# Gated units run matrix by matrix, with the first routing's weights in a second ring

## The diff under test

- The products of the gated units of blocks 1 to 3 run matrix by matrix (three blocks with one matrix, then the next) where they ran block by block (gate and value of one block, then the next).
- ScalarE writes each of the twelve results to a buffer of its own (`half_out`, over the place of V and QT, which are used later); before it wrote the gates alone to two buffers, and VectorE read the values from PSUM. VectorE makes the six sums behind all twelve products. The woven list grows by six steps.
- The first pair of pieces of `w_glu` stays in the ring for blocks 1 to 3, and isn't loaded a second time.
- The first routing's four pieces of `peer_w_q` go through two other buffers, in the place of the V ring, which is not yet in use.

In the diff, the `@@` lines give the place.

```diff
--- before.py
+++ after.py
@@ -185,11 +185,14 @@
         vidx = place(TB * SLOTS).bitcast(U32)
         gates = place(TB * SLOTS)
         KT = place(KC * T)
+        V_AT = here[0]
         V = place(TB * D)
         sgm = [arena[:, here[0] + HALF * q:here[0] + HALF * (q + 1)] for q in range(2)]
         QT = place(KC * TH)
         hTh = place(KC * TH)
 
+        half_out = {(n0, g, tb): arena[:, V_AT + ((2 * n0 + g) * (TB - 1) + tb - 1) * HALF:V_AT + ((2 * n0 + g) * (TB - 1) + tb) * HALF]
+                    for n0 in range(2) for g in range(2) for tb in range(1, TB)}
         glu_w = [arena[:, g * KC * HALF:(g + 1) * KC * HALF] for g in range(2)]
         dyn = here[0]
 
@@ -233,7 +236,7 @@
             "const_set", "dve_step", "pool_step", "act_step", "xT_in", "h_in", "par_in", "win_in0", "win_in1", "b_in", "c_in", "d_in",
             "u_full", "u_copied", "dg_set", "bpow_set", "bnat_set", "cnat_set", "decay_set", "bt_full", "bt_copied", "k_full", "m_set",
             "x_full", "x_read", "scan_done", "prods_set", "y_full", "y_taken", "sin_done", "trig_set", "w_in0", "w_in1", "lin_full", "lin_free",
-            "gate_sig", "glu_w_in", "ln_in", "lnp_free", "var_set", "std_set", "h_set", "out_done", "tri_set", "k_in", "ple_in",
+            "gate_sig", "glu_w_in", "front_in0", "front_in1", "ln_in", "lnp_free", "var_set", "std_set", "h_set", "out_done", "tri_set", "k_in", "ple_in",
             "scores_full", "scores_read", "gap_set", "gap_exp", "fidx_set", "idx_set", "vidx_set", "routed", "u_used", "v_used",
             "hot_set", "gelu_set", "part_set", "part_turned", "turned_set", "spot_set",
             "ffn_read", "z_full", "z_exp", "soft_set", "sum_full", "weights_set", "o_full", "o_copied")}
@@ -256,11 +259,11 @@
         ROUTE_NO = {key: n for n, key in enumerate(ROUTES)}
 
         def glu_pieces(n0):
-            return [piece(a["w_glu"], g * D + n0 * HALF) for g in range(2)]
-
-        W = {"glu": glu_pieces(0), ("pq", 0, 0): pieces(a["peer_w_q"][0:D, :], 4)}
-        for n0 in range(2):
-            W["glu", n0] = glu_pieces(n0)
+            return [piece(a["w_glu"], g * D + n0 * HALF) for g in (1, 0)]
+
+        FRONT = [("front", m) for m in range(4)]
+        W = {("glu", n0): glu_pieces(n0) for n0 in range(2)}
+        W["pq", 0, 0] = FRONT
         for i in (1, 2):
             W["pq", 0, i] = pieces(a["peer_w_q"][0:D, :], 4)
         for hf in range(2):
@@ -299,7 +302,7 @@
         STEPS_PLE = NORM + TURN_OVER + PRODUCTS
         STEPS_PLE_BLOCK = 1 + 1 + 2
         UNITS = [(n0, tb) for n0 in range(2) for tb in range(1, TB)]
-        STEPS_FIRST = [1 + STEPS_ROUTE[1], 2 * len(UNITS) + 1 + 1 + STEPS_ROUTE[1], NORM + TURN_OVER + STEPS_ROUTE[2]]
+        STEPS_FIRST = [1 + STEPS_ROUTE[1], 3 * len(UNITS) + 1 + 1 + STEPS_ROUTE[1], NORM + TURN_OVER + STEPS_ROUTE[2]]
         STEPS_BETWEEN = STEPS_PLE + NORM + 2 * TURN_OVER + 3 * PRODUCTS + ATTENTION + PRODUCTS + NORM + TURN_OVER + STEPS_ROUTE[2]
 
         def weave(groups, group, steps, filler, lag, late=0):
@@ -445,10 +448,19 @@
 
             def columns(key, src, m, n, c0=0, cols=TH):
 
-                linear(key, [(w_at(n % WSLOTS, k, m * P, (m + 1) * P), src[:, k * TH + c0:k * TH + c0 + cols]) for k in range(KC)], cols)
+                linear(key, [(w_of(n, k, m * P, (m + 1) * P), src[:, k * TH + c0:k * TH + c0 + cols]) for k in range(KC)], cols)
+
+            def w_of(n, k, c0=0, c1=HALF):
+                if n in FRONT:
+                    o = RING * D + (n[1] % 2 * KC + k) * HALF
+                    return arena[:, o + c0:o + c1]
+                return w_at(n % WSLOTS, k, c0, c1)
 
             def have(n):
-                pe.wait_ge(s[f"w_in{n % WSLOTS}"], 16 * (n // WSLOTS + 1))
+                if n in FRONT:
+                    pe.wait_ge(s[f"front_in{n[1] % 2}"], 16 * (n[1] // 2 + 1))
+                else:
+                    pe.wait_ge(s[f"w_in{n % WSLOTS}"], 16 * (n // WSLOTS + 1))
 
             def used(n):
                 FREE_AT[n] = len(TILE)
@@ -683,24 +695,28 @@
             for n0 in range(2):
                 if n0 == 1:
                     pe.wait_ge(s["glu_w_in"], 32)
-                for g in (1, 0):
+                for j, g in enumerate((1, 0)):
                     if n0 == 0:
-                        have(W["glu"][g])
-                        glu("glu", n0, 0, g, lambda k: w_at(W["glu"][g] % WSLOTS, k))
-                        used(W["glu"][g])
+                        n = W["glu", 0][j]
+                        have(n)
+                        glu("glu", n0, 0, g, lambda k: w_of(n, k))
                     else:
                         glu("glu", n0, 0, g, lambda k: glu_w[g][:, k * HALF:(k + 1) * HALF])
 
             def first_route(i):
                 if i == 1:
-                    for n0, tb in UNITS:
-                        for g in (1, 0):
-                            n = W["glu", n0][g]
+                    copied()
+                    for n0 in range(2):
+                        for j, g in enumerate((1, 0)):
+                            n = W["glu", n0][j]
                             have(n)
-                            glu("glu", n0, tb, g, lambda k: w_at(n % WSLOTS, k))
-                            if tb == TB - 1:
-                                used(n)
-                            yield
+                            for tb in range(1, TB):
+                                glu("glu", n0, tb, g, lambda k: w_of(n, k))
+                                if tb == TB - 1:
+                                    used(n)
+                                yield
+                    for _ in UNITS:
+                        yield
                 for _ in range(len(ROUTES[0, i]) if i else 0):
                     yield
                 yield from turn_over(("mix", 0), i // 2, h, 0, ROUTES[0, i])
@@ -937,9 +953,15 @@
 
             def first_route(i):
                 if i == 1:
-                    for n, (n0, tb) in enumerate(UNITS):
-                        yield
-                        gate(("glu", n0, tb, 1), sgm[n % 2], n)
+                    for n0 in range(2):
+                        for g in (1, 0):
+                            for tb in range(1, TB):
+                                t = TILE["glu", n0, tb, g]
+                                act.wait_ge(s["lin_full"], t + 1)
+                                act.activation(half_out[n0, g, tb], bank(BANK[t]),
+                                               ACT.Sigmoid if g else ACT.Copy).then_inc(s["lin_free"], 1)
+                                yield
+                    for _ in UNITS:
                         yield
                 if i > 0:
                     for tb in ROUTES[0, i]:
@@ -1406,12 +1428,15 @@
 
             def first_route(i):
                 if i == 1:
-                    for n, (n0, tb) in enumerate(UNITS):
+                    yield from nothing(2 * len(UNITS))
+                    for n0, tb in UNITS:
+                        dve.wait_ge(s["lin_free"], TILE["glu", n0, tb, 0] + 1)
+                        sg = half_out[n0, 1, tb]
+                        tt(sg, sg, half_out[n0, 0, tb], ALU.mult)
+                        step.settle()
+                        stt(hb(tb, n0), hb(tb, n0), ALPHA, sg, ALU.mult, ALU.add)
                         yield
-                        gated(("glu", n0, tb, 0), sgm[n % 2], tb, n0, ALPHA)
-                        if n0 == 1 and tb == TB - 1:
-                            dve.wait_ge(s["lin_free"], TILE["glu", n0, tb, 0] + 1)
-                        yield
+                    step.settle()
                 if i > 0:
                     for tb in ROUTES[0, i]:
                         layer_norm(("mix", 0), [tb], h, 0, tb == TB - 1)
@@ -1624,6 +1649,14 @@
                 c0 = g * D + HALF
                 sp.dma_start(glu_w[g].rearrange("p (k n) -> p k n", k=KC),
                              a["w_glu"][:, c0:c0 + HALF].rearrange("(k p) n -> p k n", p=P)).then_inc(s["glu_w_in"], 16)
+
+            for m in range(4):
+                if m >= 2:
+                    sp.wait_ge(s["lin_full"], FREE_AT[FRONT[m - 2]])
+                o = RING * D + m % 2 * KC * HALF
+                sp.dma_start(arena[:, o:o + KC * HALF].rearrange("p (k n) -> p k n", k=KC),
+                             a["peer_w_q"][0:D, m * HALF:(m + 1) * HALF].rearrange("(k p) n -> p k n", p=P)).then_inc(
+                                 s[f"front_in{m % 2}"], 16)
 
             also = {W["pq", 0, 2][1]: [(load_ln, 1)]}
             for hf in range(2):
```

## The computation

```python
# layer 0, end of the mixer: y is (512, 1024)
y = gelu(y)
val, gate = split(y @ w_glu, 2)          # w_glu: 1024 x 2048
h = layer_norm(ALPHA * h + val * sigmoid(gate))
# expert network, in every layer
q = h @ w_q                              # 1024 x 2048, 8 heads
s1, s2 = q1 @ k1.T, q2 @ k2.T            # 128 keys each
idx, gates = top-16 of the pairs of top-16 of s1 and top-16 of s2, softmax
act = einsum('td,thkd->thk', h, u_tab[idx])       # 16 x 8 rows of U per token
ffn = einsum('thk,thkd->td', gates * gelu(act), v_tab[idx])
h = layer_norm(ALPHA * h + ffn)
h = h + sigmoid(h @ ple_gate) * (p @ ple_w)
# layer 1: mixer is stick-breaking attention over K, V = layer_norm(h) @ w_kv
```

## Baseline

| | |
|---|---|
| time, median of 3 | 3435.16 us (3428.56 to 3443.35) |
| profiled execution, its own time | 3428.53 us |
| its span | 3426.8 us |
| mean granted TensorE clock | 0.841 of full speed |
| busy, share of the span | PE 69%, DVE 60%, ACT 21%, POOL 67% |
| DMA over the span | 353 GB/s, 1210 MB |
| chain that ended last | POOL 31%, PE 23%, DMA 21%, DVE 12%, issue 12% |

### Profiler output for the unedited kernel

The page is one execution under the profiler, slowest core; times in us unless marked ns, Lnnn a source line. Parts: engine busy times, 40 slices in busy tenths (PEclk is TensorE's granted clock), DMA queues, the critical chain, the costliest instruction groups (busy, mean ns, idle before and its releaser), DMA issues.

```text
span 3426.8 us, 28270 instructions
## 1 busy us (share of the span) xinstructions
PE 2363.7 (69%) x9392; PEld 997.2 (29%) x9392; DVE 2054.7 (60%) x4418; ACT 703.2 (21%) x1943; POOL 2291.2 (67%) x2135
## 2 busy tenths in 40 slices
PE   7575767567755589667864589787774657655676
PEld 4554323113311035323520135554340011100111
DVE  8937456757894563455896563444698464445441
ACT  4440011111111121561110021563110011101111
POOL 6301476777777776677777776665777777777763
PEclk9787888789877789888977889898896878888888
DMA  3044699999999999999999999997998999999995
GB/s 113 1 160 164 242 397 406 371 402 406 407 348 404 409 402 404 404 378 398 405 376 354 410 391 403 375 339 285 406 405 324 409 404 405 407 409 410 409 390 196
DMA packets 365873, 1210.22 MB, mean 353 GB/s; under 512 B 34976, under 2 KB 44704, under 8 KB 365728
## 3 DMA queue, kind: packets, MB, share of 16 engines
q0 software_dynamic: 294912, 1073.87, 80.5%
q1 hardware_dynamic: 70240, 132.44, 10.4%
q10 hardware_dynamic: 576, 2.10, 0.2%
HBM read 1206.18 MB, written 2.10 MB: 353 GB/s over the span
## 4 chain that ended last, share of the span: by engine, by line
POOL 31%; PE 23%; DMA 21%; DVE 12%; issue 12%; ACT 1%; SPq 0%; POOLq 0%; DVEq 0%
POOL arena L1538 30%; DMA arena<-in_peer_v,arena 17%; PE ps L439 11%; PE ps L672 7%; DVE arena L1390 3%; DMA arena<-in_peer_u,arena 3%; PE ps L593 2%; PE ps L345 2%; DVE arena L964 2%; DMA wring<-in_w_glu 1%; DVE arena L1223 1%; DVE arena L1235 1%; POOL arena L1486 1%; DMA wring<-in_w_kv 1%; DVE arena L1225 1%
## 5 line engine op out<-in xcount | busy, mean ns | idle before, releaser
L1390 DVE CUSTOM_DVE_ANT_0 arena<-arena,h 128x1024 f32<-128x1024 f32 x1024 | 1236.5, 1225 | 970.5 <-DMA arena<-in_peer_u,arena 955.7
L672 PE MATMUL ps<-arena 128*32 128x512 f32 x4096 | 1258.0, 773 | 739.4 <-DMA arena<-in_peer_v,arena 642.8
L1538 POOL DMA_INDIRECT arena<-in_peer_u,arena x1024 | 1097.2, 1071 | 517.0 <-issue 305.5
L1538 POOL DMA_INDIRECT arena<-in_peer_v,arena x1024 | 1099.7, 1074 | 484.0 <-issue 271.1
L672 PEld LDWEIGHTS ps<-arena 128*32 128x32 f32 x4096 | 209.4, 123 | 1658.3 <-DMA arena<-in_peer_v,arena 1050.8
L931 ACT ACTIVATE arena<-hot,arena 128x32 f32<-128x32 f32 x1024 | 243.1, 310 | 646.5 <-PE ps L672 645.5
L439 PE MATMUL ps<-arena,wring 128*128 128x256 f32 (+1 forms) x1792 | 362.3, 360 | 11.8 <-issue 9.9
L439 PE MATMUL ps<-wring,arena 128*128 128x512 f32 x736 | 333.7, 611 | 37.5 <-DMA wring<-in_w_glu 24.8
L439 PEld LDWEIGHTS ps<-arena,wring 128*128 128x128 f32 x1792 | 306.2, 196 | 104.5 <-issue 70.5
L799 ACT COPY arena<-ps 128x256 f32<-128x256 f32 (+2 forms) x152 | 63.2, 429 | 738.5 <-PE ps L439 663.1
L439 PEld LDWEIGHTS ps<-wring,arena 128*128 128x128 f32 x736 | 141.7, 196 | 231.1 <-issue 195.2
(11 more groups left out here) (163 smaller groups left out, 1846.1 us busy)
## 6 DMA issues: line engine op xcount, KB each, us to landing
wring<-in_peer_w_q SPq DMA_DIRECT2D x20, 2048.0 KB, 19.6
arena<-in_peer_u,arena POOLq DMA_INDIRECT x1024, 9.3
arena<-in_peer_v,arena POOLq DMA_INDIRECT x1024, 9.3
wring<-in_ple_gate SPq DMA_DIRECT2D x8, 2048.0 KB, 18.9
wring<-in_w_kv SPq DMA_DIRECT2D x8, 2048.0 KB, 18.9
wring<-in_w_glu SPq DMA_DIRECT2D x6, 2048.0 KB, 9.0
wring<-in_w_q SPq DMA_DIRECT2D x4, 2048.0 KB, 20.4
wring<-in_w_o SPq DMA_DIRECT2D x4, 2048.0 KB, 19.0
```

The lines of the kernel that those rows point to most:

```text
L672: i = pe.matmul(ps[CHUNK * r:CHUNK * r + CHUNK, 6 + n0, :], spot[q], v_ring[q][:, n0 * HALF:(n0 + 1) * HALF], start=(g == 0), stop=(g == G ...
L1390: dve.tensor_tensor_reduce(u_ring[q], u_ring[q], hb(b % TB), 1.0, 0.0, ALU.mult, ALU.add, actv[k % 2][:, n % CHUNK:n % CHUNK + 1]).then_in ...
L1538: pool.indirect_dma_start(ring[n % RING], None, table, bass.IndirectOffsetOnAxis(index[:, c:c + 1], 0)).then_inc(landed[n % RING], 16)
```

## Expected

The prediction took the end to be set by how early the stretch begins in which gathers fill the DMA. Its terms, -24 -3 +2 +1, about -25 to -27 us, took 3435.2 to 3409 us, range 3396 to 3426.

## Measured

The edit saved 0.81% of the run time.

| | before | changed |
|---|---|---|
| time, median of 4 | 3439.26 us (3428.56 to 3444.47) | 3409.81 us (3407.08 to 3413.07) |
| ratio | | 0.9919, 95% interval 0.989 to 0.9948 |
| profiled execution, its own time | 3428.53 us | 3407.18 us |
| its span | 3426.8 us | 3405.4 us |
| DMA, MB moved | 1210.22 | 1206.02 |

The kernel is 0.8% faster. The medians differ by 29 us, the two profiled executions by 21 us. The median before has risen from 3435.16 us by a fourth run, of 3444.47 us.

What follows compares the result with a forecast made beforehand.

Steps and rivals of the forecast that it cites:

- The sum as written: Start of the gather phase: weight wait gone -24, gathers running ahead -3, wait for copies +2, denser second routing +1 us.
- the second reading: Between 380 and 420 us the DMA misses 10.4 MB, or 26 us at 404 GB/s, agreeing with the gain.
- first term: Blocks 1 to 3's gated products: the 24.3 us wait for the second pair of gate weights goes, nearly all.
- The small terms: Around the twelve products: gathers running ahead -3, wait for all copies +2, denser second routing +1 us in the sum.
- the wait for all copies before the first product: A new wait at the start of the twelve products, costing 1 to 2 us.
- 22 us of products: Freeing each matrix after three products of 7.3 us gives the next load 22 us to hide behind.
- The gathers that run ahead: Block 0's dot products no longer stop at each unit for TensorE, so gathers run ahead, worth up to 5 us.
- The denser second routing: Layer norm and second routing begin some four groups later, end in the same group, denser on VectorE: 0 to 4 us.
- the strongest way to a slower kernel: Second routing not ready for block 1's gathers, which pause some 40 us: 3453 us; slower by over 0.5% had chance 0.05.
- Loads of the first routing: The first routing's own loads were hidden and stay so; no size was given.

## Review

### Why the prediction was right

**The main cause.** The kernel before lost its time in one wait: after the first six products of the gated units TensorE stood still for 24.8 us, until the second pair of gate weights had landed. ScalarE's next sigmoid waited for the product behind it (40.5 us), VectorE's next sum for that sigmoid (35.1 us), and GpSimd, which gathers the rows of U and V, for a buffer of its U ring, which only VectorE's dot products free (34.6 us). So the gathers, which fill the DMA for most of the rest of the kernel, stopped. The change releases each weight slot after its own three products and so hides that load. Two runs show that this is the whole of the gain, as far as can be measured. With the block-by-block order and the late release put back alone, and all other parts of the change kept, the kernel took 3434.45 us, ratio to the kernel before 1.0006 (0.9995 to 1.0017). With the wait alone taken out of the kernel before (the second half's units reading the first pair's weights, the same bytes loaded), it took 3407.81 us, ratio 0.9919 (0.9902 to 0.9935); the change itself gave 3409.81 us and 0.9919 (0.989 to 0.9948).

**The forecast size.** The prediction was 3409 us, 26 below the 3435.2 us of the kernel before. The difference between the profiled executions is 21.4 us, that of the medians 29 us (18 to 38 by the interval of the ratio), and the lead of the gathers settles at about 23 us. That the forecast time was met to 1 us is in part luck, as the median before had risen by 4 us when the change was measured. The sum as written, -24 -3 +2 +1, is -24 and gives 3411; 3409 leans on the second reading, 26 us for what the DMA missed between 380 and 420 us. Its first term held: TensorE's stretch shrank by 27.5 us (112.7 to 85.2); 24.8 of them are the wait and 2.7 the products themselves, 87.9 to 85.2 us (see the last section). The second reading took the whole dip for regained, and 169 GB/s were left in it between 400 and 420 us; summed from 320 to 440 us the DMA misses 25.8 us of work where it missed 44.6, 18.8 less. The small terms came to about nothing together, as the wait alone taken out gave the same ratio as the whole change: the wait for all copies before the first product took 0.6 us, where 1 to 2 were forecast, and the other two are told below.

**Three products are enough to hide a load.** The prediction set 22 us of products against a load of about the same length. The changed kernel issues the pieces at 352.1 us and 21 us later, and they land 17.8 and 19.1 us after issue, behind three products that take 20.6 us together. TensorE shows no idle time between the twelve products, but the margin is only about 1.5 to 3 us. The Trainium skill, in the page "DMA: Bandwidth & Descriptors", section "Rules for kernel authors", advises to issue a DMA early, to compute, and to wait for its semaphore late. The trace agrees: the same two loads cost 24.8 us when issued together at 369.4 us, and nothing when issued as each slot came free. Two slots alone gave no overlap, since both were held by the same stage.

**The gathers that run ahead.** The prediction gave up to 5 us, 3 in its sum, to VectorE no longer stopping at each unit. The mechanism is there (from 340 to 360 us the DMA moved 352 GB/s for 290, and the 41st U gather starts at 390.1 instead of 421.8 us), but it is worth about nothing. The U ring is then full, while no V row has been fetched yet; GpSimd stands still from 391 us for 19.7 us. With the six sums put back between the products the kernel took 3411.1 us, ratio 0.994 (0.9918 to 0.9962), against 3409.81 us and 0.9919 (0.989 to 0.9948), and block 1's first gather came 2 us later. The prediction overlooked that ScalarE's gelu of the first 32 dot products stands in its list behind the copies of eleven of the twelve products, and that VectorE's next dot product waits for it (20.1 us), so that a faster front only reaches the next stop earlier. TensorE's sums of V stand behind the products too, but no gather is held up by them here: GpSimd's first wait of over 1.5 us for them ends at 508.9 us before and at 548.0 us after the change.

**The denser second routing.** The prediction charged up to 4 us for it, 1 in its sum, and named as the strongest way to a slower kernel that block 1's gathers might wait some 40 us for it (3453 us; with the rest of its sum 40 us give 3449). They don't: they start 23.4 us earlier. The lead is even larger there than at the first V gather (11.6 us). Most of that growth is, by this account, an order of loads. Before, the next two weight pieces (2 MB each, 10.4 us together at 404 GB/s) were issued at 437.9 us, into the full DMA; now they are issued at 393.3 us and 21 us later, partly into the gap. This part is worked out from the issues and bytes; no run isolates it. It fits that with the wait alone taken out, where both pieces were issued at 413.6 us into the full DMA, the lead grew only from 24.4 to 24.8 us.

**Loads of the first routing.** The prediction said that they were hidden and would stay so. Without the second ring, and with the first pair of gate weights loaded twice, the kernel took 3409.33 us, ratio 0.9946 (0.9928 to 0.9964). The second load falls at 281 us, before the first gather. The intervals leave room for a difference of some us to the change, but the kernel before with the wait alone taken out has no second ring either and reached 0.9919. So the second ring, and the 4 MB that the DMA no longer moves, are worth nothing measurable here.

**What is left.** The stretch is now set by TensorE's 85.2 us of products, up to the eleventh, through the gelu that stands behind their copies. With the last three of the twelve cut to an eighth of their terms the products ended 18 us earlier, the stop of the gathers shrank from 19.7 to 4.0 us, and the kernel took 3398.85 us, 11 us less (6 by the ratios to the kernel before). What the DMA misses from 320 to 440 us fell from 25.8 to 16.1 us, by 9.7, and not by the 18. The same count fits every run: the profiled execution is shorter than that of the kernel before by 21.4 us with the change, 24.0 with the wait alone taken out and 27.6 with the last products cut, and the DMA misses 18.8, 23.8 and 28.5 us less. In the other three runs the two differ by at most 5 us.

### What to carry to other kernels

A ring of two weight slots hides no load if one stage holds both slots to its end: order the work so that one slot comes free while the other still has more work than a load takes, and read that load's time from the trace under the traffic it will meet. Look in the chain of waits for a wait for a large load at the start of a stage that fills the DMA. What the DMA missed there wasn't made up here: a lead of 20 to 25 us at block 1 was still there 2700 us later. Its worth is near the DMA's missing bytes, which need not be the time of the engine that stood still. Whether freeing a third engine helps depends on what stands behind the same products in the in-order lists of the others: here that was ScalarE's gelu, and the freedom was worth nothing that could be measured.

### What the runs showed of the hardware

The wait also cost TensorE its clock. Windows of the kernel before, around the end of the wait at 394 us:

```profile
core 0: us, PE busy (x) PEld busy (x) DVE busy (x) ACT busy (x) POOL busy (x), PEclk, DMA share, GB/s
372.00:394.00 22.00, 0.00 (x0) 0.00 (x0) 4.05 (x8) 0.00 (x0) 6.22 (x5) 0.50 0.97 373
394.00:396.00 2.00, 1.87 (x3) 0.84 (x4) 0.00 (x0) 0.00 (x0) 0.00 (x0) 0.50 0.00 0
396.00:398.00 2.00, 2.00 (x4) 0.97 (x3) 0.00 (x0) 0.00 (x0) 0.00 (x0) 0.50 0.00 0
398.00:400.00 2.00, 2.00 (x5) 0.77 (x5) 0.00 (x0) 0.00 (x0) 0.00 (x0) 0.79 0.00 0
400.00:410.00 10.00, 10.00 (x25) 4.50 (x24) 0.00 (x0) 0.00 (x0) 0.00 (x0) 1.00 0.00 0
```

And the changed kernel in the same stretch:

```profile
394.00:396.00 2.00, 2.00 (x6) 0.87 (x5) 0.00 (x0) 0.00 (x0) 0.00 (x0) 1.00 1.03 412
396.00:398.00 2.00, 2.00 (x6) 0.95 (x5) 0.00 (x0) 0.00 (x0) 0.00 (x0) 1.00 1.02 394
```

After 22 us without work the granted clock is 0.50 (the 1.2 GHz level), stays there until 398 us and is back at 1.00 (2.4 GHz) from 400 us on, 4 to 6 us into the products. With no wait between them it stays at 1.00. Of the groups between 320 and 440 us, the 192 matmuls take 87.9 us (mean 621 ns) before and 85.2 us (607 ns) after, so the second cold start cost 2.7 us. The Trainium skill, "TensorE: Matmul & The Clock Gate", section "What's actually happening", says that an idle TensorE falls to 1.2 GHz and that sustained work brings it to 2.4 GHz; the trace agrees.

Also unexpected was how long a weight piece takes in this phase. The two pieces issued together took 21.3 us (median) to land among the gathers, the two issued one at a time 17.8 and 19.1 us, though 2 MB at the 404 GB/s of this phase are 5.2 us.
